# A quarter of expert table V read once in blocks and multiplied densely, the rest gathered, with the U rows ahead of the V rows

### What does this kernel compute?

```python
def peer(xn, w_pq, sub_keys1, sub_keys2, expert_u, expert_v):
    q = (xt @ w_pq).reshape(T, PEER_HEADS, 2, PEER_DKEY // 2)
    s1 = einsum('thd,nd->thn', q[:, :, 0], sub_keys1)
    s2 = einsum('thd,nd->thn', q[:, :, 1], sub_keys2)
    v1, i1 = lax.top_k(s1, 16)
    v2, i2 = lax.top_k(s2, 16)
    cand = v1[..., :, None] + v2[..., None, :]            # 16 x 16 per token and head
    cidx = i1[..., :, None] * 128 + i2[..., None, :]
    top_s, pos = lax.top_k(cand, 16)
    eidx = take_along_axis(cidx, pos)
    gate = softmax(top_s)
    a = einsum('td,thkd->thk', x, expert_u[eidx])
    w = gate * gelu(a)
    return einsum('thk,thkd->td', w, expert_v[eidx])
# h = h + peer(rms_norm(h, g_ffn), ...);  out = rms_norm(h, g_final)
```

### Which lines change?

The V rows of the experts with `i1` of 96 and above (32 of 128, a quarter of the table) are no longer gathered: a V gather leaves out indices above 96 * 128 - 1. Instead SyncE reads these rows once as 32 blocks of 128 rows, and TensorE multiplies each block, for both token tiles, by a matrix of weights (expert by token). That matrix is made once for each tile after its eight heads: the tokens' expert numbers and weights are transposed, VectorE compares them with a ramp (one-hots of `i1` with the weight, and of `i2`), TensorE multiplies the two one-hots for each token, and ScalarE copies the products from PSUM. `kept` is the weight with zeros for experts that go by blocks. The V rows of tile 0 all go through TensorE's diagonals; those of tile 1 are all added by VectorE.

The order of the row slots is changed too. A step now has its 16 U gathers and then 8 V gathers of an older head (step s takes half of head (s - 1) // 2). The V rows of tile 1 come after all U rows, the blocks from their 32nd gather on, one in four. The loops over heads are unrolled, and the copy of the scores into a staging buffer is gone.

```diff
-ON_PE = TOPK // 2
+HALF = TOPK // 2
+DENSE = 32
+KEY0 = NKEYS - DENSE
+TOKENS = 4
+PER_BANK = 16
+FIRST_ROWS = 32
...
+def ring_order():
+    for s in range(ROUTER_HEADS * T):
+        yield from (("u", s, k) for k in range(TOPK))
+        if s:
+            yield from (("v", (s - 1) // 2, (s - 1) % 2 * HALF + k) for k in range(HALF))
+    yield from (("v", ROUTER_HEADS - 1, HALF + k) for k in range(HALF))
+    rows = [("v", ROUTER_HEADS + n // TOPK, n % TOPK) for n in range(ROUTER_HEADS * TOPK)]
+    yield from rows[:FIRST_ROWS]
+    each = (len(rows) - FIRST_ROWS) // DENSE
+    for b in range(DENSE):
+        yield ("d", 0, b)
+        yield from rows[FIRST_ROWS + each * b:FIRST_ROWS + each * (b + 1)]
+RING_AT = {it: n for n, it in enumerate(ring_order())}
+RING_ITEMS = list(RING_AT)
+BLOCKS_AHEAD = 8
...
+        ENTRIES = ROUTER_HEADS * TOPK
+        chosen = small(T * 2 * ENTRIES).rearrange("p (t k n) -> p t k n", t=T, k=2)
+        weight = small(T * ENTRIES).rearrange("p (t n) -> p t n", t=T)
+        kept = small(T * ENTRIES).rearrange("p (t n) -> p t n", t=T)
+        expert_id = small(T * ENTRIES, U32).rearrange("p (t n) -> p t n", t=T)
+        hot_b = small(2 * TOKENS * NKEYS).rearrange("p (s k n) -> p s k n", s=2, k=TOKENS)
         assert o[0] <= MAP_END - ROWS * D
-        expert_id = [sb(f"expert_id{n}", [P, TOPK], U32) for n in range(2)]
+        diag = arena[:, EXTRA_AT:EXTRA_AT + HALF * P].rearrange("p (k n) -> p k n", k=HALF)
+        ramp = arena[:, EXTRA_AT + HALF * P:EXTRA_AT + HALF * P + NKEYS]
+        hot_a = keys_T[:, :, :].rearrange("p s (k n) -> p s k n", k=TOKENS)
+        entries_T = mask[:, :].rearrange("p (k n) -> p k n", k=3)
+        assert TOKENS * DENSE == NKEYS and PER_BANK * DENSE == NCH
+        halves = [[x[:, t, :].rearrange("p (b n) -> p b n", b=DENSE // 2) for x in (scr, mt_rows)] for t in range(T)]
...
+        def slot(it):
+            return expert_rows[:, SLOTS[RING_AT[it] % ROWS], :]
+        def landed(eng, it):
+            n = RING_AT[it]
+            if it[0] == "d":
+                eng.wait_ge(block_landed[it[2] % BLOCKS_AHEAD], 16 * (it[2] // BLOCKS_AHEAD + 1))
+            else:
+                gathers = sum(RING_ITEMS[m][0] != "d" for m in range(n % ROWS, n + 1, ROWS))
+                eng.wait_ge(rows_landed[n % ROWS], 16 * gathers)
+        def slot_free(eng, n):
+            kind, head, k = RING_ITEMS[n - ROWS]
+            if kind == "u":
+                eng.wait_ge(dotted, head * TOPK + k + 1)
+            elif kind == "d":
+                eng.wait_ge(block_used, k + 1)
+            elif head < ROUTER_HEADS:
+                eng.wait_ge(combined, head * TOPK + k + 1)
+            else:
+                eng.wait_ge(added, (head - ROUTER_HEADS) * TOPK + k + 1)
+        def half_of(s):
+            return (s - 1) // 2, (s - 1) % 2 * HALF
...
-            sp.wait_ge(residual, 2)
+            for b in range(DENSE):
+                n = RING_AT["d", 0, b]
+                slot_free(sp, n)
+                sp.dma_start(slot(("d", 0, b)), expert_v[(KEY0 + b) * NKEYS:(KEY0 + b + 1) * NKEYS, :]
+                             ).then_inc(block_landed[b % BLOCKS_AHEAD], 16)
+            slot_free(sp, len(RING_ITEMS))
             sp.dma_start(final_gain, bcast(g_final, P)).then_inc(gain_landed, 16)
...
-            def gather(head, i, parity):
...
-                for v, table in enumerate((expert_u, expert_v)):
-                    if v == 0:
-                        hold(pool, routed, head + 1, passed)
-                    for k in range(TOPK):
-                        if v:
-                            hold(pool, dotted, head * TOPK + k + 1, passed)
-                        elif not isinstance(head, int) or head:
-                            semaphore, at = (combined, k) if k < ON_PE else (added, k - ON_PE)
-                            hold(pool, semaphore, (head - 1) * ON_PE + at + 1, passed)
-                        elif k in first_waits:
-                            semaphore, value = first_waits[k]
-                            hold(pool, semaphore, value, passed)
-                        pool.indirect_dma_start(
-                            out=expert_rows[:, SLOTS[k], :], out_offset=None, in_=table[:, :],
-                            in_offset=bass.IndirectOffsetOnAxis(ap=expert_id[parity][:, k:k + 1], axis=0),
-                        ).then_inc(rows_landed[k], 16)
...
+            pool.wait_ge(turned, STEP_G["h1", 0] + 1)
+            pool.iota(ramp, pattern=[[1, NKEYS]], base=0, channel_multiplier=0,
+                      allow_small_or_imprecise_dtypes=True).then_inc(made_ramp, 1)
...
+            def gather_u(s):
+                pool.wait_ge(routed, s + 1)
+                for k in range(TOPK):
+                    n = RING_AT["u", s, k]
+                    if n >= ROWS:
+                        slot_free(pool, n)
+                    elif k in first_waits:
+                        semaphore, value = first_waits[k]
+                        pool.wait_ge(semaphore, value)
+                    e = s % ROUTER_HEADS * TOPK + k
+                    pool.indirect_dma_start(
+                        out=slot(("u", s, k)), out_offset=None, in_=expert_u[:, :],
+                        in_offset=bass.IndirectOffsetOnAxis(ap=expert_id[:, s // ROUTER_HEADS, e:e + 1], axis=0),
+                    ).then_inc(rows_landed[n % ROWS], 16)
+            def gather_v(s, k):
+                n = RING_AT["v", s, k]
+                slot_free(pool, n)
+                e = s % ROUTER_HEADS * TOPK + k
+                pool.indirect_dma_start(
+                    out=slot(("v", s, k)), out_offset=None, in_=expert_v[:, :],
+                    in_offset=bass.IndirectOffsetOnAxis(ap=expert_id[:, s // ROUTER_HEADS, e:e + 1], axis=0),
+                    bounds_check=KEY0 * NKEYS - 1, oob_is_err=False,
+                ).then_inc(rows_landed[n % ROWS], 16)
+            for s in range(ROUTER_HEADS * T):
+                gather_u(s)
+                if s:
+                    head, k0 = half_of(s)
+                    for k in range(k0, k0 + HALF):
+                        gather_v(head, k)
+            for k in range(HALF, TOPK):
+                gather_v(ROUTER_HEADS - 1, k)
+            for s in range(ROUTER_HEADS, ROUTER_HEADS * T):
+                for k in range(TOPK):
+                    gather_v(s, k)
...
-            def diagonals(head):
+            def diagonals(head, k0):
                 act.wait_ge(weighted, head + 1)
-                if not isinstance(head, int) or head:
-                    act.wait_ge(combined, head * ON_PE)
-                for k in range(ON_PE):
-                    act.activation(diag[:, k, :], ident[:, :], ACT.Copy,
-                                   scale=weight[:, k:k + 1]).then_inc(diagonal, 1)
...
+                for k in range(k0, k0 + HALF):
+                    before = head * TOPK + k - HALF
+                    if before >= 0:
+                        act.wait_ge(combined, before + 1)
+                    at = head * TOPK + k
+                    act.activation(diag[:, k - k0, :], ident[:, :], ACT.Copy,
+                                   scale=kept[:, 0, at:at + 1]).then_inc(diagonal, 1)
+            def entries_out(t):
+                act.wait_ge(entries_turned, t + 1)
+                act.copy(entries_T, bank[7][:, 0:3 * P].rearrange("p (k n) -> p k n", k=3)).then_inc(entries_ready, 1)
+            def spread_out(t, e):
+                act.wait_ge(hot_used, (t * P + (e + 1) * PER_BANK) // TOKENS)
+                src = bank[4 + e % 4][:, :].rearrange("p (n b) -> p b n", n=PER_BANK)
+                for half in range(2):
+                    ins = act.copy(halves[t][half][:, :, e * PER_BANK:(e + 1) * PER_BANK],
+                                   src[:, half * DENSE // 2:(half + 1) * DENSE // 2, :])
+                ins.then_inc(spread, 1)
+            gates(0)
+            for s in range(ROUTER_HEADS * T):
+                if 9 <= s < 13:
+                    for e in range(2 * (s - 9), 2 * (s - 8)):
+                        spread_out(0, e)
+                gelu(s)
+                if s:
+                    diagonals(*half_of(s))
+                if s + 1 < ROUTER_HEADS * T:
+                    gates(s + 1)
+                if s == ROUTER_HEADS:
+                    entries_out(0)
+            entries_out(1)
+            for e in range(P // PER_BANK):
+                spread_out(1, e)
+                if e == 0:
+                    diagonals(ROUTER_HEADS - 1, HALF)
...
-                if s == 0:
-                    dve.sem_clear(vec_route)
-                    hold(dve, half_staged, head + 1, passed)
-                    r.n = 0
-                top16(r, half_s[:, s, :], half_left[:, s, :], top_v[:, s, :], top_i[:, s, :])
-                if s == 1:
-                    dve.sem_inc(half_used, 1)
+                a = head % ROUTER_HEADS * 2 * NKEYS + s * NKEYS
```

(193 more changed lines are left out.)

49 lines of the change are left out of this document (9 added, 40 removed).

### What did one profiled run look like?

The page is one execution under the profiler, slowest core; times in us unless marked ns, Lnnn a source line. Parts: engine busy times, 40 slices in busy tenths (PEclk is TensorE's granted clock), DMA queues, the critical chain, the costliest instruction groups (busy, mean ns, idle before and its releaser), DMA issues.

```text
span 2125.3 us, 16317 instructions
## 1 busy us (share of the span) xinstructions
PE 1319.3 (62%) x5018; PEld 899.7 (42%) x5018; DVE 1521.3 (72%) x1918; ACT 507.7 (24%) x820; POOL 904.5 (43%) x539
## 2 busy tenths in 40 slices
PE   8999999999999999235405405405405415315315
PEld 6888888888877888112202202202202102102102
DVE  5566655556545555997797797797797797797795
ACT  6545444454533453201101101101101101101101
POOL 2000000000000002777686686686685575686671
PEclk9999999999999999677757657657757667667667
DMA  8665444455553557999999999999999999999997
GB/s 270 192 183 183 155 147 148 139 173 185 174 176 109 187 178 284 422 422 421 422 422 422 422 422 422 422 422 422 421 422 421 423 422 422 422 422 422 422 421 293
DMA packets 148975, 684.23 MB, mean 322 GB/s; under 512 B 12888, under 2 KB 15280, under 8 KB 82864
## 3 DMA queue, kind: packets, MB, share of 16 engines
q0 software_dynamic: 73728, 536.90, 60.7%
q1 hardware_dynamic: 74400, 144.22, 21.3%
q10 hardware_dynamic: 784, 2.30, 0.3%
HBM read 681.28 MB, written 2.10 MB: 322 GB/s over the span
## 4 chain that ended last, share of the span: by engine, by line
PE 53%; DMA 23%; issue 8%; POOL 8%; DVE 7%; ACT 1%; POOLq 0%; DVEq 0%; SPq 0%; ACTq 0%
DMA arena<-in_expert_u_dram,expert_id 17%; PE bank L1421 14%; PE bank L1235 11%; PE bank L1237 11%; PE bank L1236 11%; POOL arena L502 8%; DMA arena<-in_expert_v_dram,expert_id 6%; DVE arena L1147 4%; PE bank L1337 1%; DVE h L1167 1%; PE bank L1344 1%; PE bank L1355 1%; DMA arena<-in_w_pq_dram 1%; PE bank L1301 1%; DMA h<-in_x_dram 0%
## 5 line engine op out<-in xcount | busy, mean ns | idle before, releaser
L1421 PE MATMUL bank<-arena 128*128 128x512 f32 x1024 | 477.7, 630 | 774.2 <-ACT arena L764 774.2
L502 POOL DMA_INDIRECT arena<-in_expert_u_dram,expert_id x256 | 450.3, 1759 | 1066.2 <-PE bank L1237 773.9
L1421 PEld LDWEIGHTS bank<-arena 128*128 128x128 f32 x1024 | 206.4, 203 | 1044.8 <-ACT arena L764 598.2
L1147 DVE CUSTOM_DVE_ANT_0 arena<-arena 128x2048 f32<-128x2048 f32 x256 | 583.3, 2290 | 38.8 <-DMA arena<-in_expert_u_dram,expert_id 37.9
L844 DVE TENSOR_TENSOR w_lo<-arena,w_hi 128x1024 fp32r<-128x1024 f32 (+1 forms) x266 | 322.5, 1213 | 315.0 <-ACT w_hi L555 313.7
L502 POOL DMA_INDIRECT arena<-in_expert_v_dram,expert_id x256 | 438.9, 1714 | 79.9 <-issue 77.7
L1167 DVE SCALAR_TENSOR_TENSOR h<-arena,h 128x2048 f32<-128x2048 f32 x128 | 301.0, 2352 | 176.3 <-DMA arena<-in_expert_v_dram,expert_id 163.0
L555 ACT CAST w_hi<-arena 128x1024 fp32r<-128x1024 f32 (+1 forms) x266 | 275.8, 1037 | 321.0 <-PE bank L1237 309.9
L1235 PE MATMUL bank<-w_hi,xt_a_hi 128*128 128x512 f32 (+1 forms) x768 | 305.8, 398 | 0.0
L1237 PE MATMUL bank<-w_hi,xt_a_lo 128*128 128x512 f32 (+1 forms) x768 | 298.0, 388 | 0.0
L1236 PE MATMUL bank<-w_lo,xt_a_hi 128*128 128x512 f32 (+1 forms) x768 | 297.2, 387 | 0.0
(11 more groups left out here) (185 smaller groups left out, 923.5 us busy)
## 6 DMA issues: line engine op xcount, KB each, us to landing
arena<-in_w_in_dram SPq DMA_DIRECT2D x56, 512.0 KB, 4.2
arena<-in_w_cv_dram SPq DMA_DIRECT2D x32, 512.0 KB, 3.7
arena<-in_w_ck_dram SPq DMA_DIRECT2D x32, 512.0 KB, 3.7
arena<-in_w_out_dram SPq DMA_DIRECT2D x32, 512.0 KB, 3.8
arena<-in_w_cq_dram SPq DMA_DIRECT2D x32, 512.0 KB, 3.8
arena<-in_w_co_dram SPq DMA_DIRECT2D x32, 512.0 KB, 3.8
arena<-in_w_pq_dram SPq DMA_DIRECT2D x32, 512.0 KB, 3.9
arena<-in_expert_u_dram,expert_id POOLq DMA_INDIRECT x256, 24.5
```

Source lines behind the costliest of these rows:

```text
L502: pool.indirect_dma_start(out=expert_rows[:, SLOTS[k], :], out_offset=None, in_=table[:, :], in_offset=bass.IndirectOffsetOnAxis(ap=expert ...
L1147: dve.tensor_tensor_reduce(expert_rows[:, SLOTS[k], :], expert_rows[:, SLOTS[k], :], mt_rows[:, t, :], 1.0, 0.0, ALU.mult, ALU.add, act_in ...
L1421: ins = pe.matmul(bank[CHUNKS * t + c][:, :], diag[:, k, :], expert_rows[:, SLOTS[k], c * NCH:(c + 1) * NCH], start=(first and k == 0), st ...
```

### What were the times without the change?

| what | value |
|---|---|
| time, median of 3 runs | 2126.0 us (2125.62 to 2126.33) |
| the profiled execution: own time, span | 2127.06 us, 2125.3 us |
| busy in the span: PE, VectorE, ScalarE, GpSimd | 1319.3, 1521.3, 507.7, 904.5 us |
| DMA engines busy, tenths in 40 slices | 8665444455553557999999999999999999999997 |
| chain that ended last: PE, DMA, issue, GpSimd, VectorE | 53%, 23%, 8%, 8%, 7% |
| TensorE matmul with expert rows, 128x512 f32, x1024 | 477.7 us busy |
| gathers of U and of V, GpSimd busy for one | 1759 ns, 1714 ns |
| from the last gathered rows' sum (first add of PSUM to h) to the end | 2115.5 to 2125.3 us |

### What was expected?

Gather transfers bound the kernel before; after the change a head's chain of 55.7 us just exceeds its transfers. Last dot at 1770 us, plus 15, 48, 301 and 17 us, gives 2151 us; predicted 2148 us, range 2108 to 2185 us.

### Did it help?

The kernel now needs 6.7% more time.

The changed kernel takes 2267.88 us (2267.37 to 2268.91) beside 2126.16 us of the kernel before in the same runs: ratio 1.0665, 95% interval 1.0653 to 1.0678, so 141.7 us slower. It moves 660.3 MB where the kernel before moved 684.2 MB.

What follows compares the result with a forecast made beforehand.

Steps and rivals of the forecast that it cites:

- The transfers bound the kernel, and one gather costs 2.48 us: From about 840 us on: expert rows pass the gather queue at 422 GB/s, 2.48 us per 1.05 MB gather; VectorE has slack.
- A head takes 55.7 us, head 0 opens a bubble: Heads: landings, last dot, routing, issue and landing total 55.7 us, against 54.6 us of transfers; bubble after head 0 about 24 us.
- One group of one-hots is 1.5 us, and four heads take 66 us: Heads 9 to 12: 32 groups of one-hot products, about 1.5 us each with waits, stretch the heads by 66 us.
- A wait of 15 us for the turned entries: After the last dot: 15 us of waiting for the turned entries before the one-hot groups.
- The last 112 adds (263 us) stand beside 258 us of transfers: End of the kernel: 263 us of adds beside 258 us of transfers, so neither side gives anything back.
- final sums and norm: End of the kernel, after the 128 adds: 17 us.
- the sum of 2151 us: Whole kernel: last dot at 1770 us, then 15 us wait, 48 us one-hots, 301 us adds, 17 us final work.
- If the queue stays full, the saved bytes count in full, 2047 us: Other outcome: queue full through routing, VectorE's additions hidden under it, about 2047 us; chance of any faster result 0.22.

### Why was the prediction wrong?

The prediction gave 2148 us, 2108 to 2185 us; the kernel took 2267.9 us. The direction and, within 2 us a head, the time of the heads were right; the stretch behind the last head was put some 105 us too short.

**The main cause of the measured outcome.** The dense path (the weight matrices and the blocks) costs more than the skip that it makes possible can save. With the new order of the gathers alone, and every V row gathered, the kernel took 2164.7 us (+38.5; about 32 of them are a queue that is half empty between heads 0 and 1, 205 GB/s from 838 to 905 us where it had been 407). With the skip added and nothing in its place it took 2116.8 us (-47.9). With the weight matrices made as well, 2213.0 us (+96.2). With the blocks, the change as it is, 2267.9 us (+54.9). So 151.1 us are paid for the dense path, and 47.9 us come back. The bytes say the same: the kernel moves 23.9 MB less, 57 us at the 422 GB/s of the kernel before, and is 141.7 us slower, so some 198 us of queue time were lost.

**"The transfers bound the kernel, and one gather costs 2.48 us": right**, for the kernel before, and for the order alone (60.1 us for a head of 24 gathers).

**"A head takes 55.7 us, head 0 opens a bubble": nearly right.** The first U rows of head 1 came at 905 us (909 forecast), and a head without one-hots took 57.3 us on average. The forecast was a chain (dots at the pace of the landings, routing, first landing) just longer than the transfers, and both were close. From the last dot of a head to the first dot of the next it gave 16.1 us (10.3 for routing, 5.8 for issue and landing): it was 15.6 to 16.0 us in the five heads whose U rows met an empty queue, and 16.2 to 19.1, on average 17.5, in the ten others. There the queue is full until shortly before the new U rows and then not quite (last dot at 1118.8 us, first one of the next head at 1135.3 us):

```profile
1118.00:1126.00 8.00, 6.49 (x10) 2.83 (x11) 7.45 (x34) 3.83 (x10) 2.67 (x2) 0.59 1.01 415
1126.00:1131.00 5.00, 5.00 (x13) 2.21 (x12) 2.61 (x9) 1.68 (x3) 1.45 (x2) 1.00 0.74 274
1131.00:1169.00 38.00, 18.69 (x44) 7.99 (x42) 29.75 (x25) 0.00 (x0) 32.81 (x18) 0.77 1.00 412
```

That the first U rows are late there because the last V rows are still landing fits these rows, but no run was made to show it. The skip was also taken as a quarter of V where it was 21.5%, which makes the transfers of a head 55.4 and not 54.6 us.

**"One group of one-hots is 1.5 us, and four heads take 66 us": right.** The three operations took 289, 292 and 684 ns, and the four heads 65.4 us on average. The Trainium skill, "VectorE: DVE Perf Modes", section "Side-by-side: where the cycles go for N=2048 bf16", gives one element a cycle in the regular mode beside a fixed part of some 150 cycles. An estimate from it for 512 elements is 698 ns, and the trace has 684 ns, so it agrees within 2%. The last dot came at 1781.9 us (1770 forecast), so 12 us of the miss lie up to there.

**"A wait of 15 us for the turned entries" (the transposed expert numbers and weights of tile 1): half of what it was.** It was 31.4 us. TensorE first had to sum the eight V rows of the step, and that took 29.8 us, 3.7 us a row:

```profile
1782.57 29.75 PE L1515 MATMUL bank<-arena 128*128 128x512 f32 x64 [27.77 <-ACT arena L838]
```

**"The last 112 adds (263 us) stand beside 258 us of transfers": this is the step that failed.** Neither side lay fully beside the other: the adds waited for rows at first, and ran on alone at the end, when few transfers were left. The one-hots and the 16 adds among them took 91 us (86 forecast). Then row 16 of tile 1 had not landed: the queue had moved 110 GB/s for 107 us, in which GpSimd waited 92.3 us for ring slots. They held rows of tile 0 that TensorE summed one by one between groups of one-hot products, every 10 us. With only these sums moved ahead, the kernel took 2228.4 us, 39.5 us less. The 258 us stood for the rows from the 32nd on, at three quarters, and the blocks, 109 MB at 422 GB/s; that the rows before them had landed by then was taken for granted. So the adds began 14.5 us late, at 1920 us, and with 127 MB still to come (by the rates of the stretches from there on, without the output), 306 us at 415 GB/s, and they took 333 us. A block's slot is freed by the block four before it, so the blocks ran ahead at TensorE's pace (226 us busy with the 32 blocks, 7 us each) while VectorE waited for rows; then, from the last block on, 35 adds ran alone. With the blocks held to the pace of the adds the kernel took 2253.1 us, 14.8 us less. With the blocks neither read nor multiplied it took 2213.0 us, 54.9 us less. The adds' own size was a little short as well: the forecast took 2.35 us for one, but one started every 2.45 us, which makes 11 of the 70 us by which these 112 adds missed.

The differences add up: 12 us in the heads, 16 us for the turned entries, 5 us in the one-hots and 14.5 us of waiting for row 16, 70 us in the last 112 adds, less 2 us in the final sums and norm, are 116 us of the 117 us between the sum of 2151 us and the time.

**"If the queue stays full, the saved bytes count in full, 2047 us": never near.** Even the skip with nothing to pay for it gave 47.9 us of the 137 us that its 57.8 MB are at 422 GB/s, since 128 adds of 2.45 us on VectorE set the last 314 us.

What stays open: the 96.2 us of the weight matrices were not taken apart in full. Some 30 us of them lie in the heads (last dot at 1782.2 us with the matrices and no blocks, 1752.6 us without both) and 66 us behind the last dot. VectorE's one-hots account for 51.8 us in the changed kernel (2216.1 us with only the first two of 64 groups computed), and the early sums give 39.5 us, but both were measured one at a time, and what they would give together was not tried. Holding the blocks to the pace of the adds gave half of the 30 us expected of it: 3 us were never there (127 MB were left at 1920 us, not 126), and 11 us went where its last 15 adds ran while the queue emptied; no run shortened that end.

### What carries over to other kernels?

Bytes taken from a full queue pay only where the queue stays full after the change: look for the engine that is next in each stretch (here VectorE with 2.45 us an add beside 1.95 us a thinned gather), and charge it with the new work. When several consumers free slots of one ring in order, ask for every stretch who holds the oldest slot and how long its engine has other work; a slow release elsewhere stops all transfers behind it. Work put in front of a phase (here one-hots and their products) should not be mixed with releases that the next phase's loads need.

### What did the runs show of the hardware?

A row that the bounded gather leaves out still has its packet, but a tiny one. Both kernels with the new order and no dense path put 73,728 packets through the gather queue. With the skip 58,479 of them are of 8 KB, with every row gathered 65,536; each of the 7057 skipped rows left a packet of 4 bytes that took 9 ns of one DMA engine. All the same the queue's time fell by 90 us only, where its bytes at the old rate make 139 us. The difference lies in the 8 KB packets that are left: 327 ns on average instead of 315 ns, 317 ns in the heads and 363 ns in the stretch of the adds. Their median is 309 ns where it was 313 ns, so it is a minority of slow ones that lifts the average. What makes them slow is not shown.

The issue of one gather on GpSimd takes longer while VectorE works on rows. The timeline of GpSimd in the changed kernel (start us, duration us), in the first two lines with no dot running and in the last one beside dots:

```profile
900.10 0.94 POOL L568 DMA_INDIRECT arena<-in_expert_u_dram,arena  x1 [40.42 <-DVEq L1196]
901.34 0.94 POOL L568 DMA_INDIRECT arena<-in_expert_u_dram,arena  x1 [0.30 <-issue]
...
924.99 2.19 POOL L568 DMA_INDIRECT arena<-in_expert_u_dram,arena  x1 [0.30 <-issue]
```

0.94 us and 2.2 us for the same instruction; beside dots that is close to the 2.48 us of the transfer. In the whole trace 110 gathers were issued while VectorE stood idle, in 0.93 to 0.99 us each, and 224 fell almost wholly into dots or adds of 128x2048 elements, at 2.20 us on average. A full queue is not the reason: from 1783 to 1813 us it moved 418 GB/s, VectorE was idle, and 17 gathers took 16.8 us. The Trainium skill, "GPSIMD Engine Reference", section "Specifications", says that GpSimd shares its SBUF interfaces with VectorE, with contention when a VectorE instruction has two SBUF inputs, as the dots have. The trace fits that, though no run here changed the dots to show it.
